# New instruction orders around the five levels of the chunk stage of an RWKV-7 mixer

## The chip, the cores and the metric

The kernel runs on one core of one Trainium2 chip. What is measured is the device time of one execution, in microseconds (us). TensorE multiplies, VectorE and ScalarE work on elements, GpSimd helps them, SyncE issues DMAs. In names of the profile PE is TensorE, PEld its weight loads, DVE VectorE, ACT ScalarE, POOL GpSimd, SP SyncE. Each engine works through its own list of instructions in the written order and waits on semaphores for the others.

## The reference

One layer of a diffusion backbone: norms with modulation, a token mixer of two branches (retention and RWKV-7 time mixing, both in two directions), and a mixture of experts. The change touches the RWKV-7 scan alone, for 8 heads of 64 over 2,304 tokens (256 of context, 2,048 latent), forwards and backwards:

```
def step(s, xt):
    wt, kt, vt, kkt, at = xt[:5]
    sa = jnp.einsum('bhvk,bhk->bhv', s, -kkt)
    s = (s * wt[:, :, None, :] + sa[..., None] * (kkt * at)[:, :, None, :]
         + vt[..., None] * kt[:, :, None, :])
    return s, jnp.einsum('bhvk,bhk->bhv', s, xt[5])
```

## The kernel before

The stage `rwkv_chunks` computes this scan in chunks. A slab is 128 tokens of one direction, of all 8 heads; there are 36 slabs (`SLABS = 2 * NT`), even ones forwards, odd ones backwards. A slab has two halves of 64 tokens: half t=0 comes first in the recurrence, t=1 after it. In a chunk the recurrence is a triangular system, and a slab goes through these parts:

- preparation: `decays` and `learning` (two products in PSUM bank PB1, then a sigmoid each on ScalarE), `running`, `centred`, `exclusive`, `key1`, `key2`, `removal`, `scaled`, `carried` on VectorE, `scale_bk`, `scale_al`, `scale_rho`, `carry` (exponentials) on ScalarE, `bonus`, `alpha`, `rho` on GpSimd; then `pairs` (products of keys, banks XB and TP), `masked` (VectorE copies them to BK), `coupling` (ScalarE, bfloat16 ATb), `turn` (transposes; `turned` copies them out), `bonus` (a small product that leaves as `bo`), `seeds` (VectorE, Xb and TTb) and `inverse_seed` (TensorE adds them into TP and TTP).
- inversion in bfloat16, five levels: `couple(l)` on TensorE makes XB, `levels(l)` on VectorE masks it to Xb, `double(l)` adds products of Xb to TP and TTP, and `copies(l + 1)` on ScalarE copies them to Tb and TTb for the next level. Level 0 needs `copies(0)` of the seed. `inverses` then copies the result to T32 and TT32.
- correction: `errors` (TensorE, then VectorE's Er and, by `rounded_error`, ErH; GpSimd's `residue` gives ImT and `rounded_inverse` TTh), and three rounds `refine(0..2)`, each a product on TensorE and a sum Gr on VectorE. The results stand in banks EB and PB0, for the two halves g of the heads.
- use of the inverse: `values`, `from_state`, `solve`, `outputs` and `state` on TensorE for t=0 and then t=1, with ScalarE's `right_side` (R), `solved` (U) and `outputs` (yo) between them. VectorE's `state` adds to the state H and multiplies it by F to give Hb, which the next slab of that direction reads.

The main loop runs over h. In a round it inverts slab h, prepares slab n = h+1, makes `decays`, `learning` and `running` of slab h+2, and uses slab p = h-1 for t=0 and slab h-2 for t=1. Four orders are written out by hand, one for each engine, in the blocks of `rwkv_chunks`; no scheduler moves anything. A wait is written `wait_ge(S[name], at(name, slab, count))`. SyncE loads slab h+2 in round h and then stores `bo` and the rows `yo`. In round h of the kernel before, TensorE's gaps hold `refine(1)` and `refine(2)` of slab p, while `errors` and `refine(0)` of slab h stand at the round's end, between the transposes of slab n.

## Time and profile before

| | |
|---|---|
| three runs | 4216.29, 4222.51 (median), 4228.59 us |
| the profiled execution's own time | 4209.31 us |
| its span, first to last instruction | 4207.5 us |
| TensorE, VectorE, ScalarE, GpSimd busy | 90%, 55%, 46%, 12% of the span |
| mean granted TensorE clock | 0.952 of 2.4 GHz |
| chunk stage, its levels | 1226 to 2231 us |

Busy times are shares of the whole span, which has stages with other limits; a matmul's duration is modelled and overlaps the next one's, so the distance between the starts of two groups says more of what TensorE has to issue. The granted clock of a stretch is 1.00 (2.4 GHz) or 0.50 (1.2 GHz), or a mean of both. A wait is idle time of an engine, with what ended it.

### The profile page before, as it was taken

How to read it: one execution, taken by the hardware profiler on the slowest of the kernel's cores; microseconds unless marked ns; L12 is line 12 of the kernel's file. 1: busy time of each engine (PE TensorE's matmuls, PEld its weight loads, DVE VectorE, ACT ScalarE, POOL GpSimd, SP SyncE). 2: the span in 40 equal slices, each digit the busy share in tenths (PEclk: the TensorE clock that was granted, in tenths of full speed). 3: DMA queues.
4: the chain of work that ended last, by engine and by line, in shares of the span. 5: the costliest groups of instructions: out<-in, count | busy, mean ns of one | idle time of the engine just before them, and what ended most of it. 6: DMA issues, size and time to landing. Idle time of an engine off the chain costs nothing. (4 is left out here: it accounts for less than half of the span.)

```text
span 4207.5 us, 93593 instructions
## 1 busy us (share of the span) xinstructions
PE 3800.6 (90%) x39634; PEld 3197.0 (76%) x39634; DVE 2296.5 (55%) x3808; ACT 1933.0 (46%) x2958; POOL 520.3 (12%) x563
## 2 busy tenths in 40 slices
PE   7999999999978898998896869899499999999993
PEld 6778878888868888888885757677388888888882
DVE  5533524434347777777775955454554444445445
ACT  5533434434346666666662343333144444444443
POOL 1000000000011221221220313300000000000000
PEclk9999999999989999999997979999599999999996
DMA  7566665555532222222223356553456666656567
GB/s 247 194 185 187 180 191 156 155 153 160 148 117 77 67 71 78 64 74 78 60 62 110 106 181 212 200 182 132 171 210 210 212 210 220 216 210 210 210 216 283
DMA packets 333046, 673.68 MB, mean 160 GB/s; under 512 B 37436, under 2 KB 218276, under 8 KB 314120
## 3 DMA queue, kind: packets, MB, share of 16 engines
q1 hardware_dynamic: 310568, 581.99, 42.2%
q0 software_dynamic: 22112, 86.41, 7.0%
q8 instruction: 279, 4.57, 0.4%
q14 instruction: 87, 0.71, 0.1%
HBM read 525.16 MB, written 143.15 MB: 159 GB/s over the span
## 5 line engine op out<-in xcount | busy, mean ns | idle before, releaser
L112 PE MATMUL fro__acc<-fro__hT_hi,fro__wh 128*128 128x512 f32 (+1 forms) x1608 | 626.1, 389 | 7.5 <-DVE fro__hT_lo L2531 4.6
L113 PE MATMUL fro__acc<-fro__hT_hi,fro__wl 128*128 128x512 f32 (+1 forms) x1608 | 614.0, 382 | 0.0
L114 PE MATMUL fro__acc<-fro__hT_lo,fro__wh 128*128 128x512 f32 (+1 forms) x1608 | 613.7, 382 | 0.0
L2015 DVE TENSOR_TENSOR pre__wl<-fin__raw,pre__wh 128x4096 fp32r<-128x4096 f32 x96 | 424.7, 4424 | 318.0 <-ACT pre__wh L1965 318.0
L2537 DVE TENSOR_TENSOR fro__wl<-prj__w,fro__wh 128x1024 fp32r<-128x1024 f32 x201 | 246.1, 1225 | 640.5 <-ACT fro__wh L2341 640.5
L1965 ACT ACTIVATE pre__wh<-fin__raw 128x4096 fp32r<-128x4096 f32 x96 | 348.6, 3631 | 192.4 <-PE exp__acc L114 192.3
L112 PE MATMUL exp__acc<-pre__wh,exp__xh 128*128 128x512 f32 x1024 | 401.9, 393 | 0.7 <-DVE exp__xl L2020 0.7
L114 PE MATMUL exp__acc<-pre__wl,exp__xh 128*128 128x512 f32 x1024 | 399.5, 390 | 0.0
L113 PE MATMUL exp__acc<-pre__wh,exp__xl 128*128 128x512 f32 x1024 | 399.3, 390 | 0.0
L112 PEld LDWEIGHTS fro__acc<-fro__hT_hi,fro__wh 128*128 128x128 f32 x1608 | 304.6, 189 | 73.8 <-issue 18.3
L113 PEld LDWEIGHTS fro__acc<-fro__hT_hi,fro__wl 128*128 128x128 f32 x1608 | 304.7, 189 | 59.1 <-issue 3.6
L114 PEld LDWEIGHTS fro__acc<-fro__hT_lo,fro__wh 128*128 128x128 f32 x1608 | 304.5, 189 | 58.7
L2351 ACT ACTIVATE fro__zo<-fro__acc 128x512 f32<-128x512 f32 (+1 forms) x136 | 79.6, 585 | 462.4 <-PE fro__acc L114 462.4
L112 PEld LDWEIGHTS exp__acc<-pre__wh,exp__xh 128*128 128x128 f32 x1024 | 192.8, 188 | 42.7 <-DVE pre__wl L2015 2.1
L114 PEld LDWEIGHTS exp__acc<-pre__wl,exp__xh 128*128 128x128 f32 x1024 | 192.6, 188 | 40.8
L113 PEld LDWEIGHTS exp__acc<-pre__wh,exp__xl 128*128 128x128 f32 x1024 | 192.7, 188 | 39.3
L660 DVE TENSOR_TENSOR rwc__Xb<-rwc__XB,rwc__level 128x256 bf16<-128x256 f32 x360 | 136.0, 419 | 145.7 <-PE rwc__XB L833 144.5
L2341 ACT ACTIVATE fro__wh<-prj__w 128x1024 fp32r<-128x1024 f32 x201 | 211.9, 1055 | 0.0
L112 PE MATMUL exp__acc<-pre__wh,exp__hh 128*128 128x512 f32 x512 | 203.5, 397 | 0.0
L114 PE MATMUL exp__acc<-pre__wl,exp__hh 128*128 128x512 f32 x512 | 200.1, 391 | 0.0
L113 PE MATMUL exp__acc<-pre__wh,exp__hl 128*128 128x512 f32 x512 | 199.8, 390 | 0.0
L417 ACT ACTIVATE rwc__Tb<-rwc__TP 128x256 bf16<-128x256 f32 x360 | 119.9, 378 | 50.7 <-PE rwc__TP L843 44.7
(433 smaller groups left out, 8031.9 us busy)
## 6 DMA issues: line engine op xcount, KB each, us to landing
fin__raw<-in_w_x SPq DMA_DIRECT2D x96, 2048.0 KB, 7.5
prj__w<-in_w_z SPq DMA_DIRECT2D x201, 512.0 KB, 4.1
s_zT<-fro__zo SPq DMA_DIRECT2D x128, 256.0 KB, 4.6
fro__wm<-in_w_mod POOLq DMA_DIRECT2D x16, 1024.0 KB, 5.7
mix__gate<-s_zT SPq DMA_DIRECT2D x64, 256.0 KB, 3.6
prj__xin<-in_tokens SPq DMA_DIRECT2D x18, 512.0 KB, 5.3
rwc__kS<-s_kS SPq DMA_DIRECT2D x36, 256.0 KB, 3.2
rwc__kkn<-s_kkn SPq DMA_DIRECT2D x36, 256.0 KB, 3.4
```

The costliest lines, as they stand in the source:

```text
L112: pe.matmul(out, sh, mh, start=first, stop=False)
L113: pe.matmul(out, sl, mh, start=False, stop=False)
L114: return pe.matmul(out, sh, ml, start=False, stop=last)
L417: cp = lambda out, in_, n: act.activation(out, in_, ACT.Copy).then_inc(S[n], 1)
L660: tt(Xb[:, g, :, :], h4(XB[g]), level[:, j % 2, l, None, :].to_broadcast([P, GH, HC]), ALU.mult).then_inc(S["xd"], 1)
L1965: act.activation(wh[s][:, :, :], raw[s][:, :, :], ACT.Copy).then_inc(w_hi, 1)
L2015: ve.tensor_tensor(wl[s][:, :, :], raw[s][:, :, :], wh[s][:, :, :], ALU.subtract).then_inc(w_lo, 1)
L2341: act.activation(wh[s % 3][:, :, :], w[s % 3][:, :, :], ACT.Copy).then_inc(split_hi, 1)
L2351: act.activation(zo[i % 4][:, 0:n], acc[t % 3][:, 0:n], fn).then_inc(kept, 1)
L2537: ve.tensor_tensor(wl[s % 3][:, :, :], w[s % 3][:, :, :], wh[s % 3][:, :, :], ALU.subtract).then_inc(split_lo, 1)
```

## The change

It rewrites the orders of TensorE, VectorE and ScalarE in the main loop. No instruction is added or dropped in a round; the products are the same.

- `errors` and `refine(0)` of a slab move from the end of its own round into the next one: they stand in the gaps of levels 0 and 1, `refine(1)` after `double(1)`, `refine(2)` after `double(2)`, and `values(p, 0)` after `couple(3)`. Each gap of the levels now holds one part.
- `inverse_seed(n)` and `copies(0, n)` move ahead of the loop's turn, before `learning(h + 2)` and the last two transposes.
- TensorE's `bonus` writes bank PB1 instead of XB0 and comes between `double(4)` and `pairs(n, 0)`; `decays` waits for its copy, and `couple(0)` no longer does.
- VectorE's `state` is split in `summed` (the sum H) and `faded` (the product Hb).

```diff
@@ -474,7 +474,7 @@
                 act.wait_ge(S["bonm"], at("bonm", j))
                 if j:
                     act.wait_ge(b_out, 16 * j + START)
-                cp(bo[:, :], XB[0][:, 0:C], "bonc")
+                cp(bo[:, :], PB[1][:, 0:C], "bonc")
...
@@ -529,55 +529,57 @@
                 coupling(0, g)
             for k in range(3):
                 turned(0, k)
+            bonus(0)
+            copies(0, 0)
             decays(1)
...
+                    right_side(h - 1, 0)
                 if inverting:
                     inverses(h)
                 if prepare:
+                    bonus(n)
+                if exists(h - 1):
+                    solved(h - 1, 0)
+                if prepare:
+                    carry(n)
                     coupling(n, 0)
-                if exists(h - 1):
-                    outputs(h - 1, 0)
                 if h + 2 < SLABS:
                     decays(h + 2)
                 if prepare:
+                    turned(n, 0)
                     coupling(n, 1)
-                    for k in range(3):
-                        turned(n, k)
+                if exists(h - 1):
+                    outputs(h - 1, 0)
+                if prepare:
+                    copies(0, n)
                 if h + 2 < SLABS:
                     learning(h + 2)
                 if prepare:
-                    bonus(n)
+                    turned(n, 1)
+                    turned(n, 2)
 
...
@@ -706,47 +710,51 @@
                 if inverting:
                     levels(0, h)
                 if exists(h - 1):
-                    refine(1, h - 1, 0)
-                    refine(1, h - 1, 1)
+                    for g in range(NG):
+                        errors(h - 1, g)
+                        rounded_error(h - 1, g)
                 if prepare:
                     centred(n)
                 if inverting:
                     levels(1, h)
+                if exists(h - 1):
+                    refine(0, h - 1, 0)
+                    refine(0, h - 1, 1)
                 if prepare:
                     exclusive(n)
+                if inverting:
+                    levels(2, h)
+                if exists(h - 1):
+                    refine(1, h - 1, 0)
+                    refine(1, h - 1, 1)
+                if prepare:
+                    key1(n)
+                if inverting:
+                    levels(3, h)
                 if exists(h - 1):
                     refine(2, h - 1, 0)
                     refine(2, h - 1, 1)
                 if prepare:
-                    key1(n)
-                if inverting:
-                    levels(2, h)
-                if prepare:
                     key2(n)
-                if exists(h - 2) and exists(h):
-                    state(h - 2, 1)
-                if inverting:
-                    levels(3, h)
-                if prepare:
                     removal(n)
-                    scaled(n)
-                    carried(n)
                 if inverting:
                     levels(4, h)
                 if prepare:
+                    scaled(n)
+                if exists(h - 2) and exists(h):
+                    summed(h - 2, 1)
+                if prepare:
+                    carried(n)
+                if exists(h - 2) and exists(h):
+                    faded(h - 2, 1)
+                if prepare:
                     masked(n, 0)
-                if exists(h - 1):
-                    state(h - 1, 0)
-                if prepare:
                     masked(n, 1)
                     for g in range(NG):
                         seeds(n, g)
-                if inverting:
-                    for g in range(NG):
-                        errors(h, g)
-                        rounded_error(h, g)
-                    refine(0, h, 0)
-                    refine(0, h, 1)
+                if exists(h - 1):
+                    summed(h - 1, 0)
+                    faded(h - 1, 0)
                 if h + 2 < SLABS:
                     running(h + 2)
...
-                    pe.wait_ge(S["asg"], at("asg", j - 1))
-                if j >= 4:
-                    pe.wait_ge(S["yc1"], at("yc1", j - 4))
+                    pe.wait_ge(S["bonc"], at("bonc", j - 1))
                 for q in range(4):
...
-                pe.wait_ge(S["trc"], at("trc", j, 2))
+                pe.wait_ge(S["asg"], at("asg", j))
+                if j >= 3:
+                    pe.wait_ge(S["yc1"], at("yc1", j - 3))
                 pe.wait_ge(S["bonp"], at("bonp", j))
                 for q in range(4):
-                    m = mm(XB[0][32 * q:32 * q + 32, 0:C], ones32[:, :], bon[:, q, :], start=True, stop=True, skip_group_check=True)
+                    m = mm(PB[1][32 * q:32 * q + 32, 0:C], ones32[:, :], bon[:, q, :], start=True, stop=True, skip_group_check=True)
                 m.then_inc(S["bonm"], 1)
 
             def inverse_seed(j):
@@ -824,7 +832,6 @@
 
             def couple(l, j):
                 if l == 0:
-                    pe.wait_ge(S["bonc"], at("bonc", j))
                     pe.wait_ge(S["trc"], at("trc", j, 3))
                 for g in range(NG):
                     pe.wait_ge(S["tbc"], at("tbc", j, 2 * l + g + 1))
@@ -939,79 +946,80 @@
                 pairs(0, z)
             for k in range(3):
                 turn(0, k)
+            bonus(0)
             pe.wait_ge(low_in[1], 64 + START)
             pe.wait_ge(low_ok, 2 + START)
+            inverse_seed(0)
             decays(1)
             learning(1)
-            bonus(0)
             for h in range(SLABS + 2):
                 p, n, inverting, prepare = h - 1, h + 1, h < SLABS, h + 1 < SLABS
                 if inverting:
-                    inverse_seed(h)
+                    couple(0, h)
+                if exists(p):
+                    errors(p, 0)
+                    errors(p, 1)
+                if inverting:
+                    double(0, h)
                 if exists(h - 2):
                     values(h - 2, 1)
+                if exists(p):
+                    refine(0, p, 0)
+                    refine(0, p, 1)
+                if inverting:
+                    couple(1, h)
+                if exists(h - 2):
                     from_state(h - 2, 1)
                 if inverting:
-                    couple(0, h)
+                    double(1, h)
                 if exists(p):
                     refine(1, p, 0)
                     refine(1, p, 1)
                 if inverting:
-                    double(0, h)
+                    couple(2, h)
                 if exists(h - 2):
                     solve(h - 2, 1)
                 if inverting:
-                    couple(1, h)
+                    double(2, h)
                 if exists(p):
                     refine(2, p, 0)
                     refine(2, p, 1)
                 if inverting:
-                    double(1, h)
-                if exists(h - 2) and exists(h):
-                    state(h - 2, 1)
-                if inverting:
-                    couple(2, h)
+                    couple(3, h)
                 if exists(p):
                     values(p, 0)
-                    from_state(p, 0)
                 if inverting:
-                    double(2, h)
+                    double(3, h)
                 if exists(h - 2):
                     outputs(h - 2, 1)
+                    if exists(h):
+                        state(h - 2, 1)
                 if inverting:
-                    couple(3, h)
-                if exists(p):
-                    solve(p, 0)
-                if inverting:
-                    double(3, h)
                     couple(4, h)
                 if exists(p):
-                    state(p, 0)
-                if h + 2 < SLABS:
-                    decays(h + 2)
+                    from_state(p, 0)
                 if inverting:
                     double(4, h)
                 if prepare:
+                    bonus(n)
                     pairs(n, 0)
                 if exists(p):
-                    outputs(p, 0)
+                    solve(p, 0)
                 if prepare:
                     pairs(n, 1)
                     turn(n, 0)
-                if inverting:
-                    errors(h, 0)
+                if h + 2 < SLABS:
+                    decays(h + 2)
+                if exists(p):
+                    state(p, 0)
+                    outputs(p, 0)
+                if prepare:
+                    inverse_seed(n)
+                if h + 2 < SLABS:
+                    learning(h + 2)
                 if prepare:
                     turn(n, 1)
                     turn(n, 2)
-                if inverting:
-                    errors(h, 1)
-                    refine(0, h, 0)
-                if h + 2 < SLABS:
-                    learning(h + 2)
-                if inverting:
-                    refine(0, h, 1)
-                if prepare:
-                    bonus(n)
 
 
 def rwkv_mix(nc, T):
```

TensorE, the end of a round and the start of the next, before (numbers are those of buffers; slab p's in v_t0 and Gr0, T32 that of slab h):

```order
L859 MATMUL rwc__EB<-rwc__T32,rwc__BK1 64x64 x8
L802 MATMUL rwc__XB0<-rwc__ident,rwc__beta 128x128 x4
L802 MATMUL rwc__XB1<-rwc__ident,rwc__kappa 128x128 x4
L859 MATMUL rwc__PB0<-rwc__T32,rwc__BK1 64x64 x8
L871 MATMUL rwc__EB<-rwc__TTh,rwc__ErH 64x64 x8
L772 MATMUL rwc__PB1<-rwc__aS1,rwc__a2 128x128 x4
L871 MATMUL rwc__PB0<-rwc__TTh,rwc__ErH 64x64 x8
L809 MATMUL rwc__XB0<-rwc__bon,rwc__ones32 32x128 x4
L819 MATMUL rwc__TP0<-rwc__ident2b,rwc__TTb 64x64 x8
L821 MATMUL rwc__TTP<-rwc__TTb,rwc__ident2b 64x256 x2
L819 MATMUL rwc__TP1<-rwc__ident2b,rwc__TTb 64x64 x8
```

and now:

```order
L827 MATMUL rwc__TP0<-rwc__ident2b,rwc__TTb 64x64 x8
L829 MATMUL rwc__TTP<-rwc__TTb,rwc__ident2b 64x256 x2
L827 MATMUL rwc__TP1<-rwc__ident2b,rwc__TTb 64x64 x8
L829 MATMUL rwc__TTP<-rwc__TTb,rwc__ident2b 64x256 x2
L778 MATMUL rwc__PB1<-rwc__aS1,rwc__a2 128x128 x4
L808 MATMUL rwc__XB0<-rwc__ident,rwc__beta 128x128 x4
L808 MATMUL rwc__XB1<-rwc__ident,rwc__kappa 128x128 x4
L840 MATMUL rwc__XB0<-rwc__Tb,rwc__ATb 64x64 x8
L840 MATMUL rwc__XB1<-rwc__Tb,rwc__ATb 64x64 x8
L866 MATMUL rwc__EB<-rwc__T32,rwc__BK1 64x64 x8
L866 MATMUL rwc__PB0<-rwc__T32,rwc__BK1 64x64 x8
L850 MATMUL rwc__TP0<-rwc__Xb,rwc__TTb 64x64 x8
```

The two products `errors` (T32 with BK1) stood between the transposes, with `refine(0)` (TTh with ErH) and `bonus` behind them; now seeds, `learning` and two transposes stand together, `couple(0)` follows them, and `errors` comes after it.

VectorE, from level 1 on, before (Xb are the levels, Gr the sums of `refine`):

```order
L660 TENSOR_TENSOR rwc__Xb<-rwc__XB0,rwc__level 128x256
L660 TENSOR_TENSOR rwc__Xb<-rwc__XB1,rwc__level 128x256
L613 TENSOR_TENSOR rwc__D2<-rwc__D,rwc__sg 128x512
L673 TENSOR_TENSOR rwc__Gr0<-rwc__EB,rwc__TT32 128x256
L673 TENSOR_TENSOR rwc__Gr0<-rwc__PB0,rwc__TT32 128x256
L598 SCALAR_TENSOR_TENSOR rwc__kd<-rwc__av,rwc__kka0 128x512
L660 TENSOR_TENSOR rwc__Xb<-rwc__XB0,rwc__level 128x256
L660 TENSOR_TENSOR rwc__Xb<-rwc__XB1,rwc__level 128x256
L609 TENSOR_TENSOR rwc__kd<-rwc__kd,rwc__kS0 128x512
L682 TENSOR_TENSOR rwc__H1<-rwc__EB,rwc__Hb1 64x256 x2
```

and from level 2 on, now:

```order
L662 TENSOR_TENSOR rwc__Xb<-rwc__XB0,rwc__level 128x256
L662 TENSOR_TENSOR rwc__Xb<-rwc__XB1,rwc__level 128x256
L675 TENSOR_TENSOR rwc__Gr1<-rwc__EB,rwc__TT32 128x256
L675 TENSOR_TENSOR rwc__Gr1<-rwc__PB0,rwc__TT32 128x256
L600 SCALAR_TENSOR_TENSOR rwc__kd<-rwc__av,rwc__kka1 128x512
L662 TENSOR_TENSOR rwc__Xb<-rwc__XB0,rwc__level 128x256
L662 TENSOR_TENSOR rwc__Xb<-rwc__XB1,rwc__level 128x256
L675 TENSOR_TENSOR rwc__Gr1<-rwc__EB,rwc__TT32 128x256
L675 TENSOR_TENSOR rwc__Gr1<-rwc__PB0,rwc__TT32 128x256
L611 TENSOR_TENSOR rwc__kd<-rwc__kd,rwc__kS1 128x512
```

`refine(2)` of slab p (the Gr rows ahead of `kd<-kd,kS`) stood ahead of level 2, and stands now behind level 3.

## Rows read from the trace of the kernel before

**Rows 1.** five stretches of the chunk stage: us, busy (x) by engine, TensorE clock, DMA share, GB/s.
```profile
1302.80:2187.60 884.80, 796.35 (x21582) 721.53 (x21584) 665.15 (x1459) 568.36 (x1148) 183.52 (x186) 0.96 0.25 72
1733.39:1760.69 27.30, 24.67 (x702) 22.45 (x704) 21.46 (x48) 18.32 (x38) 5.91 (x6) 1.00 0.27 76
1760.69:1788.41 27.72, 25.08 (x702) 22.54 (x704) 21.37 (x49) 18.27 (x38) 5.92 (x6) 1.00 0.26 75
1499.38:1529.68 30.30, 27.67 (x706) 25.08 (x704) 21.56 (x48) 18.42 (x38) 5.93 (x6) 0.89 0.24 68
1498.90:1505.70 6.80, 6.80 (x120) 5.91 (x116) 2.31 (x4) 2.12 (x5) 0.00 (x0) 0.50 0.86 245
```

**Rows 2.** waits of TensorE, 1300 to 2200 us: total us, times, longest.
```profile
PE rwc__EB L871 <- DVE rwc__ErH L669: 50.5, 32, 1.6
PE rwc__EB L919 <- DVE rwc__Gr L673: 14.7, 25, 0.9
PE rwc__TP L843 <- DVE rwc__Xb L660: 8.1, 26, 0.4
PE rwc__XB L833 <- ACT rwc__Tb L417: 4.1, 18, 0.4
```

**Rows 3.** timeline of TensorE at a slab's end: start, us, operation, idle before.
```profile
1754.79 0.68 PE L859 MATMUL rwc__EB<-rwc__T,rwc__BK 64*64 64x64 f32 x16
1755.40 0.66 PE L802 MATMUL rwc__XB<-rwc__ident,rwc__beta 128*128 128x128 f32 x4
...
1756.42 0.68 PE L859 MATMUL rwc__PB<-rwc__T,rwc__BK 64*64 64x64 f32 x16
1758.67 0.31 PE L871 MATMUL rwc__EB<-rwc__TTh,rwc__ErH 64*64 64x64 bf16 x8 [1.56 <-DVE rwc__ErH L669]
```

**Rows 4.** timeline of TensorE at the first level.
```profile
1735.84 0.44 PE L833 MATMUL rwc__XB<-rwc__Tb,rwc__ATb 64*64 64x64 bf16 x16
1736.11 0.66 PE L871 MATMUL rwc__EB<-rwc__Gr,rwc__Er 64*64 64x64 f32 x16
1736.61 0.63 PE L871 MATMUL rwc__PB<-rwc__Gr,rwc__Er 64*64 64x64 f32 x16
```

**Rows 5.** timeline of VectorE in the same slab.
```profile
1736.19 0.75 DVE L660 TENSOR_TENSOR rwc__Xb<-rwc__XB,rwc__level 128x256 bf16<-128x256 f32 x2 [1.58 <-PE rwc__XB L833]
1736.87 0.41 DVE L673 TENSOR_TENSOR rwc__Gr<-rwc__EB,rwc__TT 128x256 f32<-128x256 f32 x1
1737.29 0.43 DVE L673 TENSOR_TENSOR rwc__Gr<-rwc__PB,rwc__TT 128x256 f32<-128x256 f32 x1
...
1744.56 2.23 DVE L688 TENSOR_TENSOR rwc__Hb<-rwc__H,rwc__F 64x256 f32<-64x256 f32 x2
...
1748.72 0.69 DVE L637 TENSOR_TENSOR rwc__beta<-rwc__bb,rwc__e_bk 128x512 f32<-128x512 f32 x1
...
1754.68 0.85 DVE L688 TENSOR_TENSOR rwc__Hb<-rwc__H,rwc__F 64x256 f32<-64x256 f32 x2
1755.56 1.29 DVE L645 TENSOR_TENSOR rwc__BK<-rwc__TP,rwc__quad 128x512 f32<-128x512 f32 x2
```

**Rows 6.** timeline of ScalarE around its two table loads.
```profile
1739.35 1.28 ACT L440 ACT_TABLE_LOAD   x1
1740.64 0.63 ACT L440 ACTIVATE rwc__e_bk<-rwc__D 128x512 f32<-128x512 f32 x1
1741.30 0.66 ACT L417 ACTIVATE rwc__Tb<-rwc__TP 128x256 bf16<-128x256 f32 x2
...
1756.06 0.60 ACT L423 ACTIVATE rwc__sg<-rwc__PB 128x512 f32<-128x512 f32 x1
```

**Rows 7.** timeline of GpSimd in the same slab.
```profile
1745.06 1.45 POOL L385 TENSOR_TENSOR rwc__AR<-rwc__kkn,rwc__e_al 128x512 f32<-128x512 f32 x1
...
1751.66 1.42 POOL L395 TENSOR_TENSOR rwc__ImT<-rwc__ident,rwc__T 128x256 f32<-128x256 f32 x2 [3.57 <-ACT rwc__T L417]
```

**Rows 8.** timeline of SyncE's queue: an issue.
```profile
1733.97 1.59 SPq L326 DMA_DIRECT2D s_bonus<-rwc__bo  x1
```

More of the change, by code:

```diff
@@ L537, in _ @@
                 if inverting:
[L538 removed]
+                    copies(1, h)
                 if exists(h - 2):
@@ L673, in refine, with summed, faded @@
                 tt(Gr[j % 2][:, g, :, :], h4(RB[g]), TT32[:, g, :, :], ALU.add).then_inc(S["gd"], 1)
-            def state(j, t):
+            def summed(j, t):
+                d = j % 2
+                ve.wait_ge(S[f"sm{t}"], at(f"sm{t}", j))
+                for o in range(2):
+                    r = side(o)
+                    ins = tt(H[d][r, :, :], EB[r, 0:256].rearrange("p (q c) -> p q c", q=4), Hb[d][r, :, o, :], ALU.add)
+                ins.then_inc(S[f"hadd{t}"], 1)
+            def faded(j, t):
                 d = j % 2
                 u, k = (j, 1) if t == 0 else (j + 2, 0)
-                ve.wait_ge(S[f"sm{t}"], at(f"sm{t}", j))
-                hb = Hb[d][:, :, :, :]
-                for o in range(2):
-                    r = side(o)
-                    ins = tt(H[d][r, :, :], EB[r, 0:256].rearrange("p (q c) -> p q c", q=4), hb[r, :, o, :], ALU.add)
-                ins.then_inc(S[f"hadd{t}"], 1)
                 ve.wait_ge(S["fex"], at("fex", u))
```

23 lines of the change are left out of this document (7 added, 16 removed).

## The prediction

> **What bounds the kernel now.** I read the page first: TensorE is busy 90% of the span, and the chunk stage, where the change lies, is 1,000 us of the 4,207.5. Nothing outside it is edited, so all that follows is one number: how long a slab takes. The table of stretches gives it. The 31 slabs between the scan at 1302.80 and the one at 2187.60 take 884.80 us, 28.54 each. Undisturbed slabs take 27.30 and 27.72, at a granted clock of 1.00; a disturbed one takes 30.30, at a mean of 0.89 [rows 1]. So 27.5 us is the slab at full clock, and 28.54 − 27.5 = 1.04 us a slab, 32 us over the 31, is what falls of the clock cost.
>
> What stops TensorE? The list of its waits, over 900 us or 31.5 slabs: 50.5 us (32 times, up to 1.6) for ErH, 14.7 for Gr before the state, 8.1 for Xb, 4.1 for Tb, together 77.4 or 2.5 us a slab [rows 2]. The timeline shows the first: `errors` starts at 1756.42 and issues in about 0.61 (the distance from 1754.79 to 1755.40), and `refine(0)` starts at 1758.67, so TensorE issues nothing for 1.6 us; VectorE is at `masked` and `seeds`, and comes to Er only then [rows 3]. It also shows where the clock falls: from 1498.90 to 1505.70 it is 0.50 [rows 1], less than a us behind `refine(0)` of that slab. I take the wait for what brings the clock down, though most slabs with the wait keep their clock: 32 us by 2.8 a fall (30.30 − 27.5) are 11 or 12 slabs of 31.
>
> VectorE is busy 21.46 of 27.30 us, ScalarE 18.32, GpSimd 5.91 [rows 1]: none is full, but each answers in its written order, and that order sets when it answers.
>
> **What the change removes.** Nothing of work: 702 matmuls a slab before and after. TensorE's part is 27.30 less its idle time. By the spacing of the groups' starts I count 23.8 us of issue a slab; the modelled busy time, with its tails, is 24.67 [rows 1], so 23.8 to 24.7. A perfect order would give 2.6 to 3.5 us a slab, and 31 × 3 = 93 us is the most that the stage can return at full clock.
>
> The 1.6 us for ErH go: `errors` of slab p is issued behind `couple(0)`, VectorE makes Er and ErH directly behind the level (1.4 us of work), and `double(0)` and `values` (1.6 us of issue together) lie between. The 0.5 us for Gr before `state(h-2, 1)` goes too, since that part stands after level 3 now.
>
> **What it adds: I walk one round, t=0 at `couple(0)`.** TensorE issues without a stop to the end of `refine(2)` at about 8.95: `couple` 0.27 and one half of a `refine` 0.50 [rows 4], `double` 0.5 plus a filler each. Four waits stand behind that.
>
> (a) `couple(3)` waits for Tb. ScalarE, after `copies(2)`, has a load of exp's table, 1.28, and e_bk, then Tb starts 1.95 after the load's start (1739.35 to 1741.30) [rows 6]: 0.1 to 0.2 us lost.
>
> (b) `values(p, 0)` writes PB0, which VectorE still reads in `refine(2)`, and VectorE does that behind level 3. From the first level's rows: `couple` at 1735.84 [rows 4], Xb at 1736.19, Gr at 1736.87 and 1737.29, each 0.42 [rows 5]. So the last Gr ends 1.87 after the `couple`, TensorE resumes 0.1 later, and has issued 0.27 by then: 1.6 us, or 1.5 less what (a) has already taken. This is a new wait as long as the one removed; before, `refine(2)` was answered ahead of level 2 and hid behind `double(1)`. Queued behind it are `double(3)`, and behind that ScalarE's `copies(4)`.
>
> (c) `pairs(n, 0)` waits for `scaled`. Fillers as above put level 4's Xb at 14.8; 0.68 later beta starts, beta and kappa are 0.6 to 0.69 each (1748.72) [rows 5], so kappa ends at 16.8, and TensorE is through `double(4)` and `bonus` at 16.6: 0.2 us; 0.45 where GpSimd is in `rho` and holds VectorE.
>
> (d) `inverse_seed` for g=1 waits for a chain over two engines. VectorE, from kappa on, has `summed` 0.9, `carried` 0.35 and `faded` 0.85 (1754.68) [rows 5] and starts `masked` at 18.9; then masked(0) 1.29 (1755.56) [rows 5], ATb 0.4, the sigmoid table's load 1.28, sg 0.6 (1756.06) [rows 6], v_t 0.6, ATb 0.4, seeds 0.6, the last ones counted like Gr's 0.42 and sg's 0.6: 24.1. TensorE, with `pairs`, `solve`, a transpose, `decays`, `state` and `outputs` of about 1 us each but for the transpose's 0.5, comes at 23.2 and has 0.25 to issue for g=0: 0.5 to 0.7 us. Then (e) `couple(0)` of the next slab waits for the last `turned`: ScalarE has yo, two Tb, av, then two copies of 0.5 behind the transposes: 0.8 us.
>
> Sum: 23.8 + 0.15 + 1.55 + 0.2 + 0.5 + 0.8 = 27.0, and 27.9 if GpSimd is in VectorE's way in (c) and (d). The row for that: the two Hb products take 2.23 us at 1744.56, beside GpSimd's AR of 1.45 at 1745.06, and 0.85 at 1754.68, with GpSimd idle [rows 5, 7]. Now `faded(h-2, 1)` comes at about 18.0, beside ImT and TTh, which before began at 1751.66, just behind T [rows 7]. By the rows it costs between nothing and 1.4 us; I take 0.4, as ImT's pair is nearly over by then, plus 0.25 for beta. Half of that reaches the round's end: 27.6.
>
> The Trainium skill, SBUF — State Buffer, section "SBUF: two separate sides", says VectorE with two SBUF inputs and GpSimd share a port pair as an exclusive lock, and the loser waits for the whole instruction. The trace agrees in kind, 2.23 beside 0.85. By that rule each of the two Hb products waits for one GpSimd instruction, and the sum would be 27.9.
>
> The table loads stay two a slab. For the one in (d) ScalarE starts it without waiting for TensorE. The Trainium skill, ScalarE: Activation LUTs, section "What ACT_TABLE_LOAD costs", puts a switch at about 2.66 us with a drain; the row here is 1.28 us with the next activation 1.29 behind it. By the page's figure chain (d) and the slab would be 1.4 longer, 29.0; the row decides.
>
> SyncE's queue: loads of slab h+2, the store of `bo` and two of `yo` keep their order. `bo` is made about 10 us earlier in its round and its store, at 1733.97 in the profile [rows 8], follows the loads, with over 10 us until `bo` is written again: no cost; if the cover went, ScalarE would stop in front of U. The split of `state` and the bank of `bonus` cost nothing by themselves (same instructions, and PB1 is free between yo and `decays`). Start and end of the stage: one more couple of answers in a row at the end, 0 to 4 us.
>
> **Sum.** At full clock 27.6 against 27.5: nothing, within 0.4 either way, or ±12 us over the 31. What remains is the clock. If it no longer falls, the stage gains 31 × (28.54 − 27.6) = 29 us. From the profiled execution's own 4209.3 that is 4180; the three runs' median lies 13 above that execution (4222.5), and so I say 4193.
>
> Does the clock still fall? The new longest stop is 1.5 us instead of 1.6, between `refine(2)` and `values`, where the old one lay between `errors` and `refine(0)`. A fall followed the old one in 11 or 12 of 31 slabs, and did not in the others; I take a stop that is a tenth shorter to be followed by few or none. This is the weakest step, and no row here shows a stop of that length by itself.
>
> **The rivals.**
> - Same: the wait (b) brings the clock down as often as the old one did. Slab 27.6 + 1.04 = 28.64: 4212 in the profile's terms, 4225 for the median. For it: the stop's length is nearly the same. Chance 0.26.
> - Slower: VectorE is the pacemaker of the round. If GpSimd's ImT and TTh hold both Hb products for their length, `faded` takes 2.2 as at 1744.56 [rows 5], masked(0) and all of chain (d) come 1.4 later, the slab is 28.3 at full clock, and the longer stop in front of `inverse_seed` keeps the clock falling as before, 29.3. Then 4209 + 31 × 0.8 = 4234, the median 4247. It decides from `faded` at about 1.6 us on. Against it: ImT's first half is over when `faded` begins. Chance 0.22.
> - Faster by much more: (b) is shorter than I count, the parts fit, slab 26.9: 4158, the median 4171. It needs VectorE to answer `refine(2)` before level 3, which its order excludes. Chance 0.07, inside "faster".
>
> **Numbers.** The likeliest case, clock restored and the slab unchanged, has 0.45 and its own range is 4178 to 4206; with the one above, faster has 0.52, same 0.26, slower 0.22. 0.3%, 13 us, is about what a measurement of this kernel can tell from no change. The range reaches from the case above it, 4165, into the slower one, 4242, and leaves 2 in 10 out.
>
> **What would show it.** In the profile of the changed kernel: ErH gone from TensorE's waits; instead `values` (PB after Gr) with 1.3 to 1.7 us a slab, XB (`couple`) after ScalarE's kappa_t with 0.5 to 1.0, TP of the seeds after TTb with 0.3 to 0.8; scans 27.2 to 28.0 apart; a clock of 1.00 in the stage instead of 0.96. A clock still at 0.96, or a `faded` of two us beside ImT, would make it wrong.

## The result, and the profile after

The changed kernel is slower: 4265.8 us median (4259.1 to 4272.6, four runs) against 4223.6 (4216.3 to 4228.6) for the kernel before on the same chip, a ratio of 1.010, with a 95% interval of 1.008 to 1.013. The prediction said 4193 and held faster for likelier than not, so it was wrong in its sign, and the time lies above its range, which ended at 4242. One of the ten executions of e1 below was in a slower state (4333.7 us); its ratio leaves it out.

First the stretches of the changed kernel, with the columns of [rows 1]: the 31 slabs, one undisturbed slab, a disturbed one, and a piece within that one.

```profile
1301.02:2239.74 938.72, 808.87 (x21572) 745.05 (x21571) 632.62 (x1458) 561.64 (x1147) 196.24 (x186) 0.91 0.24 69
1851.36:1878.67 27.31, 23.75 (x699) 21.87 (x698) 20.47 (x47) 17.84 (x38) 6.26 (x6) 1.00 0.26 75
1481.82:1515.64 33.82, 29.63 (x705) 27.36 (x705) 20.44 (x48) 18.24 (x38) 6.54 (x6) 0.82 0.21 61
1498.00:1508.00 10.00, 10.00 (x209) 9.16 (x206) 4.82 (x12) 4.23 (x10) 5.71 (x6) 0.53 0.02 3
```

The undisturbed slab takes 27.31 us where [rows 1] had 27.30 and 27.72: at full clock the new order is as long as the old one. But the mean slab is 938.72 / 31 = 30.28 against 28.54. The clock of the 31 slabs is 0.91 instead of 0.96; by the trace's clock records TensorE falls to half clock (1.2 GHz) 23 times in them, for 177.5 us in all, where the kernel before had 11 falls and 68.3 us.

The waits of TensorE, 1300 to 2200 us, in the columns of [rows 2]:

```profile
PE rwc__PB L891 <- DVE rwc__Gr L675: 40.7, 30, 1.4
PE rwc__XB L840 <- ACT rwc__kappa_t L417: 23.5, 30, 0.8
PE rwc__TP L827 <- DVE rwc__TTb L657: 13.9, 29, 0.5
PE rwc__PB L878 <- issue: 8.5, 8, 2.3
PE rwc__EB L878 <- issue: 7.6, 8, 1.9
PE rwc__TTP L855 <- issue: 6.4, 5, 1.7
PE rwc__XB L840 <- issue: 5.6, 8, 0.8
PE rwc__TP L827 <- issue: 5.2, 12, 0.6
```

The 50.5 us for ErH of [rows 2] are gone. The first three rows are the waits that the prediction called (b), (e) and (d). The rows with "issue" come to 46.9 us with the smaller ones not shown, against 11.3 before: TensorE stood still and waited for nothing that the profile shows. One of them, in the timeline of TensorE (a slab's level 2):

```profile
1429.94 0.22 PE L855 MATMUL rwc__TTP<-rwc__TTb,rwc__Xb 64*64 64x64 bf16 x2
1431.91 0.25 PE L855 MATMUL rwc__TTP<-rwc__TTb,rwc__Xb 64*64 64x64 bf16 x4 [1.74 <-issue]
1431.97 0.79 PE L878 MATMUL rwc__EB<-rwc__Gr,rwc__Er 64*64 64x64 f32 x14
```

The stop is inside one group of small products of `double(2)`, with no semaphore between its instructions. I took from the trace all distances over 0.4 us between the starts of two neighbouring matmuls that no semaphore explains: 37 of them, 43.2 us, against 14 and 12.1 us before (a stop beside a wait can be counted either way, so such sums hold to within 3 us). Most are inside a group. They come back at a fixed distance in the program: those that end at 1494.3, 1554.9, 1617.1, 1678.2, 1739.0 and 1799.9 are 1,388 matmuls apart each, about two slabs. The queue that brings the program itself (its row, 1300 to 2200 us: packets, MB, share) moves 16 KB a packet:

```profile
q8 instruction: 164, 2.69, 1.3%
```

These stops are waits for code: 35 of the 37 end 1.2 to 1.6 us behind the end of a packet of this queue, where only 7 in 100 of all the matmuls start at that distance from one, and all 14 stops of the kernel before do so too. The packets themselves take as long as before (median 1.0 us), so it is not their own transfer that became longer. What competes for the DMA engines at that time is seen in SyncE's queue, the loads of slab h+2 and the first store behind them:

```profile
1422.83 0.59 SPq L322 DMA_DIRECT2D rwc__kS<-s_kS  x1
...
1426.55 0.51 SPq L322 DMA_DIRECT2D rwc__rrk<-s_rrk  x1
1427.10 0.50 SPq L326 DMA_DIRECT2D s_bonus<-rwc__bo  x1
```

The loads wait for the last transpose of slab n. In the kernel before that stood ahead of the wait for ErH, `learning`, `bonus` and the seeds, and the loads were issued beside these, the first 5.4 us ahead of `couple(0)`; their bytes moved from about 4 us ahead of it to 3 us behind it, so into level 0. Now `couple(0)` follows the last transpose (at 1422.38 here) and the first large load is issued 0.45 us behind it, so the bytes move 2 to 9 us behind it, beside levels 0 to 2, where TensorE issues many small bfloat16 products.

### The profile page after: what moved, and what is told of

It is laid out like the page before. It is cut to its first block and busy times, and to the rows that moved or that the text cites. A ratio compares the mean times of both kernels' runs of the same rounds, so it can differ in the third digit from the quotient of the medians.

```text
span 4270.7 us, 93593 instructions
## 1 busy us (share of the span) xinstructions
PE 3818.2 (89%) x39634; PEld 3227.3 (76%) x39634; DVE 2262.2 (53%) x3808; ACT 1926.2 (45%) x2958; POOL 533.5 (12%) x563
```

## The experiments

All times are medians of a kernel's runs, all ratios against the kernel before on the same chip, where its median lay between 4213.7 and 4223.6 us; so compare kernels by their ratios. "Slab" is the mean of the 31 slabs of the profile in us, "half clock" the length of all falls to 1.2 GHz that begin in them, "late code" the sum of the distances described above.

| run | median us | ratio (95%) | slab | half clock | late code |
|---|---|---|---|---|---|
| before | 4223.6 | | 28.54 | 68.3 | 12.1 |
| after | 4265.8 | 1.010 (1.008 to 1.013) | 30.28 | 177.5 | 43.2 |
| e1 refine(2) answered early | 4206.8 | 0.999 (0.997 to 1.001) | 28.62 | 64.9 | 41.3 |
| e2 transposes early | 4223.9 | 1.002 (1.000 to 1.004) | 28.93 | 143.4 | 37.9 |
| e3 both | 4176.4 | 0.991 (0.988 to 0.994) | 27.96 | 68.3 | 44.2 |
| e4 before, errors early | 4170.1 | 0.991 (0.988 to 0.994) | 27.36 | 10.2 | 29.4 |
| e5 after, late loads | 4212.5 | 1.000 (0.998 to 1.001) | 28.44 | 88.7 | 9.3 |
| e6 before, loads and stores beside levels 0 to 2 | 4249.4 | 1.009 (1.006 to 1.013) | 29.81 | 112.6 | 13.3 |
| e7 e4, late loads | 4139.6 | 0.982 (0.979 to 0.985) | 26.59 | 3.4 | 0 |
| e8 e3, late loads and more | 4127.9 | 0.980 (0.977 to 0.983) | 26.20 | 51.2 | 7.1 |
| e9 before, late loads | 4166.1 | 0.987 (0.984 to 0.990) | 27.28 | 3.4 | 0 |
| e10 e7, loads beside levels 0 to 2 | 4156.9 | 0.985 (0.982 to 0.988) | 27.16 | 27.3 | 10.9 |
| e11 e5, loads beside levels 3 and 4 | 4206.4 | 0.998 (0.996 to 1.000) | 28.45 | 99.0 | 7.7 |
| e12 e8, faded behind seeds | 4105.1 | 0.973 (0.969 to 0.976) | 25.45 | 3.4 | 3.3 |
| e13 e9, about 0.45 us more work a slab | 4265.1 | 1.012 (1.009 to 1.014) | 30.30 | 191.2 | 0 |
| e14 e1, late loads | 4165.1 | 0.988 (0.985 to 0.991) | 27.36 | 23.9 | 8.5 |

**e1 to e3: the two new stops of the changed kernel.** e1 lets VectorE answer `refine(2)` ahead of level 3, which takes stop (b) away:

```diff
                     key1(n)
-                if inverting:
-                    levels(3, h)
                 if exists(h - 1):
                     refine(2, h - 1, 0)
                     refine(2, h - 1, 1)
+                if inverting:
+                    levels(3, h)
```

> The changed kernel with one edit: on VectorE the two sums of refine(2) of slab p stand ahead of level 3 instead of behind it. Theory A (the stop in front of values(p, 0), 1.4 us in the trace after, is what the clock's falls follow): the stop is gone, an undisturbed slab goes from 27.3 to 26.0 us and the stage's clock from 0.91 to 0.98 or more; 31 slabs of 30.28 become some 26.3 each, 4266 - 123 = about 4140 us. Theory B (the falls follow the new order of the products, whatever the stop): the slab loses 1.3 us, the clock stays at 0.91, 4266 - 40 = about 4225 us.

Measured: 1.1% less than the changed kernel by the ratios, and half clock from 177.5 to 64.9 us: the stop costs much more than its own 1.36 us a slab, by the falls that follow it. The late code stays (41.3). Part of the gain is lost at the next place: `pairs(n, 0)` now waits 19.6 us in all for kappa, up to 1.7, since VectorE comes to beta while GpSimd is in `rho`.

e2 puts the last two transposes and their copies ahead of `learning`, on TensorE and ScalarE, against stop (e):

```diff
-                if h + 2 < SLABS:
-                    learning(h + 2)
                 if prepare:
                     turn(n, 1)
                     turn(n, 2)
+                if h + 2 < SLABS:
+                    learning(h + 2)
```

> The changed kernel with one edit on TensorE and ScalarE: the last two transposes of slab n and their copies stand ahead of learning(h + 2), so couple(0) no longer waits for the copy kappa_t. The stop in front of values(p, 0) is left. Theory A: the falls stay nearly as they are, since that stop stays; the undisturbed slab loses the 0.8 us wait, 27.3 to 26.5, and the kernel comes to about 4266 - 25 = 4240 us with a clock of 0.91. Theory B: the clock moves with the order of the products at the slab's end; if it comes back to 0.96 or more, about 4190 us.

> The changed kernel with both edits: refine(2) answered ahead of level 3 on VectorE, and the last two transposes with their copies ahead of learning(h + 2). Theory A: undisturbed slab 27.3 - 1.3 - 0.8 = 25.2 us, unless VectorE, busy 20.5 us of it, or the seeds' wait takes some back (then 25.6), clock 0.98 or more: about 4266 - 31 x 4.8 = 4117 us. Theory B: clock 0.91, about 4200 us.

e2 gains 0.8% on the changed kernel and e3 1.9%, the sum of the two parts. That is more than the whole loss of 1.0%: without the two stops the changed order is faster than the kernel before, although its loads stand where the change has them and the late code stays (37.9 and 44.2 us). So the late code is a cost that all three still carry.

**e4: the part of the change that pays, in the old order.** The kernel before with VectorE's Er and ErH of the first half ahead of the seeds; nothing on TensorE moves.

```diff
                     masked(n, 1)
-                    for g in range(NG):
-                        seeds(n, g)
                 if inverting:
-                    for g in range(NG):
-                        errors(h, g)
-                        rounded_error(h, g)
+                    errors(h, 0)
+                    rounded_error(h, 0)
+                if prepare:
+                    for g in range(NG):
+                        seeds(n, g)
+                if inverting:
+                    errors(h, 1)
+                    rounded_error(h, 1)
```

> The kernel before with one edit: on VectorE errors and rounded_error for g=0 stand ahead of the seeds instead of behind them, so that TensorE's stop in front of refine(0) is 0.5 us instead of 1.6. All products stay in their old order. Theory A: the clock's falls (0.96 in the stage) go with the stop, and the slab loses another 1.1 us less what the later seeds cost: 31 x (28.54 - 26.5) = 63, about 4160 us at a clock of 1.00. Theory B: the slab loses 1.1 us and the clock stays 0.96: about 4190 us.

Measured: 0.991. What the large change was to do about ErH is to be had by this alone, and half clock falls from 68.3 to 10.2 us. But the late code rises from 12.1 to 29.4 us, although TensorE's order and the place of the loads are those of before (first large load 4.7 us ahead of `couple(0)`, their bytes again 4 us ahead of it to 3 us behind it). For TensorE only the stop for ErH at the slab's end is shorter. So more late code does not need loads that have moved.

**e5: the loads.** The changed kernel, where SyncE issues the six large loads (kS to rrk) of slab h+2 behind the stores, and only once `decays(h + 2)` is through. They then run beside the end of the round.

```diff
                 if exists(h - 2):
                     store_rows(h - 2, 0)
+                if h + 2 < SLABS:
+                    sp.wait_ge(S["um"], at("um", h + 2))
+                    load_names(h + 2)
```

> The changed kernel with one edit on SyncE: six of the eight loads of slab h+2 (kS to rrk) wait for decays(h + 2), late in the round, instead of running during levels 0 to 2. Theory C (TensorE's stops inside a group of matmuls, 43 us in 900 in the changed kernel against 12 before, are code that arrives late because its transfers stand behind these loads): the stops fall to 15 us or less, and the clock's falls that follow them go too; 4266 - 30 - 15 = about 4220 us. Rival D (the code is late wherever many small matmuls follow each other, whatever the loads do): stops stay at 35 to 45 us and the time within 10 us of 4266.

```profile
1302.20:2183.76 881.56, 775.29 (x21579) 714.03 (x21578) 634.09 (x1457) 558.00 (x1148) 194.07 (x186) 0.95 0.27 73
```

The late code falls from 43.2 to 9.3 us and half clock to 88.7, and the 31 slabs take 57.2 us less (938.72 − 881.56); the time is 1.0% less. So loads at that place cost the changed kernel 1.0%. Whether this is its loss against the kernel before, e9 has to say, where the kernel before gets the same edit.

**e6: the same loads, moved in the kernel before.** They wait for `couple(0, h)` too, so that they meet the levels.

```diff
                         sp.wait_ge(S[n], at(n, h))
+                    sp.wait_ge(S["xm"], at("xm", h, 2))
```

> The kernel before with one edit on SyncE: the eight loads of slab h+2 wait also for couple(0, h), so that they run during levels 0 to 2, some 4 us later than before. Orders of all engines as before. Theory C: stops inside groups rise from 12 to some 30 or 40 us in 900, with more of the clock's falls; 4222 + 25 to 45 = about 4255 us. Rival D: nothing changes, 4215 to 4225 us.

Slower by 0.9%, but not by late code, which stays at 13.3 us. The waits of ScalarE and of TensorE, 1300 to 2200 us, show another cause:

```profile
ACT rwc__yo L418 <- DMA s_y<-rwc__yo: 25.7, 23, 2.4
...
PE rwc__XB L834 <- ACT rwc__Tb L418: 27.1, 27, 2.3
```

The stores of yo are queued behind the loads, ScalarE waits to write yo again, and Tb comes late behind it. So this run doesn't show that the place of the loads beside the levels makes code late by itself; e10 asks again, without the late stores.

**e9, e7, e10, e11: where the loads may stand.** e9 is the kernel before with e5's edit, e7 is e4 with it. e10 lets e7's six loads start earlier, behind `couple(0, h)` and the stores:

```diff
-                    sp.wait_ge(S["um"], at("um", h + 2))
+                    sp.wait_ge(S["xm"], at("xm", h, 2))
```

and e11 lets e5's start behind `couple(3, h)`:

```diff
-                    sp.wait_ge(S["um"], at("um", h + 2))
+                    sp.wait_ge(S["xm"], at("xm", h, 8))
```

> The kernel before with the six loads of slab h+2 behind decays(h + 2), nothing else. Theory C (code for TensorE arrives late because the loads are ahead of it): the 12 us of stops inside groups go, the stop for ErH and the falls that follow it stay: 4219 - 12 = about 4205 us. Rival D: unchanged, within 5 us.

> The kernel before with VectorE's errors for g=0 ahead of the seeds (4170 us by itself, with 29 us of stops inside groups and an undisturbed slab of 26.7) and with the six loads behind decays(h + 2). Theory C: the stops fall to 10 us or less: about 4150 us. Rival D: 4170 us as without it.

> The kernel of e7 (before, with errors for g=0 ahead of the seeds, 4140 us, no stops inside groups) with its six loads started behind couple(0, h) instead of behind decays, and behind the stores of the slab, so that no store is late as in e6. Theory C: stops of 20 us or more return, as the loads run beside levels 0 to 2, which are many small matmuls: about 4170 us. Rival E (e7's gain has another cause than the loads' place in the round, such as the order of loads and stores): 4140 us.

> The kernel of e5 (changed, six loads behind decays, 4212 us, 9 us of stops) with its six loads started behind couple(3, h) instead. They run beside levels 3 and 4. Theory C (any place among small matmuls makes the code late): stops of 25 us or more, about 4240 us. If only levels 0 to 2 matter: 4212 us.

Of e9 the 31 slabs, one slab, and TensorE's longest wait, 1300 to 2200 us:

```profile
1302.34:2148.06 845.72, 763.41 (x21582) 694.33 (x21584) 662.97 (x1458) 566.62 (x1148) 183.49 (x186) 1.00 0.28 76
1629.21:1656.35 27.14, 24.46 (x702) 22.26 (x704) 21.30 (x48) 18.22 (x38) 5.91 (x6) 1.00 0.28 75
```

```profile
PE rwc__EB L882 <- DVE rwc__ErH L680: 53.0, 34, 1.6
```

The expectation of a smaller gain missed. The wait for ErH is there in every slab, as long as in [rows 2], and yet the clock is 1.00, with one fall in 31 slabs. The theory that this stop by itself brings the clock down falls with it. e7 adds 0.5% to that.

e9 also corrects the reading of e5. Late loads take 1.3% off the kernel before and 1.0% off the changed one, so with them the changed order is still slower, by 1.2% (0.9995 / 0.9872). At full clock the two slabs are alike, 27.14 to 27.47 us in e9 and from 27.15 us in e5; the difference is 15 falls of 88.7 us in e5 against one of 3.4 us. The place of the loads is thus a cost in both kernels, and not by itself what made the change lose.

In e10 the first large load is issued 0.5 us behind `couple(0)`, as in the changed kernel, and the late code comes back only to 10.9 us; theory C wanted 20 or more. So in the old order loads beside levels 0 to 2, even together with a shorter stop for ErH, do not give 43 us. What else in the changed order makes so much of it is open. e11 loses none of e5's gain (late code 7.7): loads beside levels 3 and 4 hardly cost anything.

**e13: why the same stop is followed by a fall in one kernel and not in another.** e9, and `decays` computes two of its four products twice.

```diff
-                for q in range(4):
+                for q in (0, 1, 0, 1, 2, 3):
```

> The kernel before with the late loads (as the run with late loads alone), and `decays` computes two of its four products twice: two more 128x128 float32 matmuls a slab, about 0.45 us by the spacing of the others, ahead of `double(4)`. Results are unchanged; nothing else moves, and the wait for ErH of 1.8 us (start to start) stays in every slab. With late loads alone one fall of the clock followed these 31 stops, and the slabs were 27.14 to 27.26 us. Theory W (whether the stop is followed by a fall depends on when it comes, so on how long a slab is, and not on late code): the falls come back, 7 to 14 of them, mean slab 28.2 to 28.9, time 4195 to 4220. Rival X (the falls in the kernel before came from late code beside the stop): code still isn't late, at most 2 falls, mean slab 27.65 to 27.8, time 4179 to 4186.

```profile
1299.19:2238.51 939.32, 855.33 (x21700) 776.45 (x21700) 665.82 (x1458) 569.74 (x1148) 183.44 (x186) 0.90 0.25 68
1661.60:1692.22 30.62, 27.90 (x704) 25.25 (x700) 21.41 (x48) 18.34 (x38) 5.91 (x6) 0.89 0.24 67
```

This is the clearest result of the study. 0.45 us more work a slab makes it 30.30 instead of 27.28 us and the kernel 2.5% slower, with no late code and the same wait for ErH. In 27 of the 31 slabs (30.5 to 30.8 us long) the clock falls 1.4 to 1.9 us behind the stop's end; the four others take 27.8. So a stop of 1.8 us is followed by a fall if it comes at one moment and not if it comes at another, and the length of the slab, which sets when the next stop comes, decides between 1 and 27 falls. Theory W said 7 to 14 falls and missed their number. The likely reason, not tested by itself, is what a fall does: it lengthens its slab by 2.8 us, and at that length the next stop is followed by a fall again (falls in neighbouring long slabs begin 30.72 us apart). The run also limits what e9 proves: with a slightly longer slab the old order with late loads loses more (1.012) than the changed one with them (e5, 1.000).

**e14: both causes out of the changed kernel.** e1 and e5 together.

> The changed kernel with two edits at once: VectorE answers `refine(2)` ahead of level 3, and the loads of slab h+2 come late. It leaves stops (d) of 0.5 and (e) of 0.8 us and removes (b) and the late code. Theory (the changed order's loss is the stop (b) with the falls behind it, and the late code): half-clock time below 20 us in 31 slabs against 177.5, mean slab 26.6 to 27.0, time 4150 to 4170. Rival (the falls move to the two stops left): 50 us or more at half clock, mean slab 27.5 or more, time 4180 or more.

```profile
1302.74:2150.81 848.07, 752.13 (x21579) 692.76 (x21578) 659.05 (x1457) 557.63 (x1148) 203.29 (x186) 0.99 0.28 75
```

4165 us, and the clock back at 0.99: the stop (b) and the place of the loads together hold nearly all of the half clock (23.9 us are left of 177.5). But half clock was to be below 20 us, and the slab is 27.36, more than the 26.6 to 27.0 expected. The reason is a new stop of up to 1.7 us, which 5 of the 7 falls follow. It is in TensorE's waits and in one slab of VectorE and GpSimd:

```profile
PE rwc__XB L806 <- DVE rwc__kappa L651: 38.8, 25, 1.7
```

```profile
1674.91 1.70 DVE L650 TENSOR_TENSOR rwc__beta<-rwc__bb,rwc__e_bk 128x512 f32<-128x512 f32 x1
1676.53 1.21 DVE L651 TENSOR_TENSOR rwc__kappa<-rwc__kd,rwc__e_bk 128x512 f32<-128x512 f32 x1
```

```profile
1674.78 1.29 POOL L400 TENSOR_TENSOR rwc__AR<-rwc__rS,rwc__e_rho 128x512 f32<-128x512 f32 x1
1676.43 1.90 POOL L406 TENSOR_TENSOR rwc__ImT<-rwc__ident,rwc__T 128x256 f32<-128x256 f32 x2 [0.37 <-ACT rwc__T L428]
```

Beta takes 1.70 us where [rows 5] have 0.69. GpSimd's rho ends at 1676.07, and beta 0.54 us behind that. The Trainium skill, SBUF — State Buffer, section "SBUF: two separate sides", has VectorE with two SBUF inputs and GpSimd exclude each other for a whole instruction; these rows agree in kind.

**e8 and e12: the best orders found.** e8 is e3 with the late loads, and keys and exponentials moved so that beta isn't held: `key1` behind `centred`, `key2` behind `exclusive`, `scale_rho` ahead of `copies(4)`. e12 puts `faded(h-2, 1)` behind the seeds as well:

```diff
-                if exists(h - 2) and exists(h):
-                    faded(h - 2, 1)
                 if prepare:
                     masked(n, 0)
                     masked(n, 1)
                     for g in range(NG):
                         seeds(n, g)
+                if exists(h - 2) and exists(h):
+                    faded(h - 2, 1)
```

> The changed kernel with refine(2) answered ahead of level 3, the last transposes ahead of learning(h + 2), key1 and key2 of slab n behind centred and exclusive and scale_rho ahead of copies(4) (so that GpSimd is done before scaled), and the six loads behind decays(h + 2). Theory A with C: undisturbed slab 25.5 us, clock 0.98 or more, stops inside groups 10 us: 4266 - 31 x 4.5 = about 4125 us. If only theory A holds: 4155 us. If a new wait of VectorE (20.5 us busy of 25.5) takes its place: 4170 us.

> The kernel of e8 with faded(h - 2, 1) behind the seeds on VectorE, so that masked(n, 0), ATb, the table load and the seeds come 0.9 us earlier or more. The stop in front of inverse_seed, 0.75 us, after which the clock fell 15 times in e8, goes, and TensorE's seed for g=1 waits less. Theory A: slab 25.3 to 24.9 at full clock, falls 3 or fewer: about 4128 - 21 - 12 = 4095 us. If VectorE becomes the pacemaker through summed(h - 1, 0) and running: 4125 us.

Of e12 the 31 slabs and one slab, and TensorE's waits, 1300 to 2100 us:

```profile
1296.73:2085.70 788.97, 740.79 (x21586) 685.91 (x21582) 629.74 (x1457) 563.10 (x1148) 184.33 (x186) 1.00 0.30 81
1600.80:1626.03 25.23, 23.67 (x706) 21.79 (x702) 20.27 (x48) 17.91 (x38) 5.94 (x6) 1.00 0.29 77
```

```profile
PE rwc__TP L860 <- DVE rwc__Xb L673: 20.2, 31, 0.7
PE rwc__TP L837 <- DVE rwc__TTb L668: 15.1, 31, 0.5
PE rwc__PB L901 <- DVE rwc__Gr L686: 8.6, 32, 0.3
```

e12 takes 4105.1 us (4095 expected), 2.7% less than the kernel before and 3.7% less than the changed one (0.9725 / 1.0101). No stop over 0.7 us is left to a semaphore, and TensorE is busy 23.67 of 25.23 us. e8 lacks only the last edit: its 15 falls (51.2 us) all follow the stop before and within `inverse_seed`, and its slabs without half clock take 25.1 to 26.2 us.

## Why the prediction was wrong

The sum for a slab at full clock came out nearly right; what failed lies outside it. First the terms of that sum.

- **Wait (b)**: predicted 1.5 us, measured 40.7 / 30 = 1.36. VectorE does `refine(2)` behind level 3, and TensorE stands until the last Gr. VectorE's and TensorE's timelines of the changed kernel:

```profile
1861.82 0.76 DVE L662 TENSOR_TENSOR rwc__Xb<-rwc__XB,rwc__level 128x256 bf16<-128x256 f32 x2 [0.83 <-PE rwc__XB L840]
1862.49 0.41 DVE L675 TENSOR_TENSOR rwc__Gr<-rwc__EB,rwc__TT 128x256 f32<-128x256 f32 x1
1862.82 0.41 DVE L675 TENSOR_TENSOR rwc__Gr<-rwc__PB,rwc__TT 128x256 f32<-128x256 f32 x1
...
1867.54 1.04 DVE L639 TENSOR_TENSOR rwc__beta<-rwc__bb,rwc__e_bk 128x512 f32<-128x512 f32 x1
...
1870.96 0.84 DVE L692 TENSOR_TENSOR rwc__Hb<-rwc__H,rwc__F 64x256 f32<-64x256 f32 x2
1871.83 1.29 DVE L647 TENSOR_TENSOR rwc__BK<-rwc__XB,rwc__quad 128x512 f32<-128x512 f32 x2
```

```profile
1861.47 0.44 PE L840 MATMUL rwc__XB<-rwc__Tb,rwc__ATb 64*64 64x64 bf16 x16
1863.29 0.27 PE L891 MATMUL rwc__PB<-rwc__v_t,rwc__BK 64*64 64x64 f32 x1 [1.38 <-DVE rwc__Gr L675]
```

- **Waits (d) and (e)**: predicted 0.5 and 0.8, measured 13.9 / 29 = 0.48 and 23.5 / 30 = 0.78. (a) and (c) don't appear among the waits: 0.15 and 0.2 predicted, so these two terms were too large.
- **The slab at full clock**: predicted 27.6 (27.0 to 27.9), measured 27.31. The prediction's own numbers give about 27.3: half of 0.4 and 0.25 on top of 27.0, and not the whole. The slip is worth 9 us over the 31 slabs, toward a faster forecast, and doesn't touch the miss.
- **The table loads**: 1.28 us each, as [rows 6] had it, with the next activation right behind. ScalarE's timeline:

```profile
1873.15 0.42 ACT L417 ACTIVATE rwc__ATb<-rwc__BK 128x256 bf16<-128x256 f32 x1 [0.75 <-DVE rwc__BK L647]
1873.59 1.28 ACT L423 ACT_TABLE_LOAD   x1
1874.88 0.60 ACT L423 ACTIVATE rwc__sg<-rwc__PB 128x512 f32<-128x512 f32 x1
```

- **GpSimd in VectorE's way**: one of two instructions took longer in every slab. In the 13 slabs like this one `faded` took 0.84, since ImT ended half a microsecond before, and beta 1.02 to 1.05 beside rho, 0.35 more than in [rows 5], where 0.25 was allowed. In the other 18 beta took 0.68 and `faded` 1.16 to 1.30, up to 0.46 more, where 0.4 was allowed. GpSimd's rows here:

```profile
1866.75 1.27 POOL L389 TENSOR_TENSOR rwc__AR<-rwc__rS,rwc__e_rho 128x512 f32<-128x512 f32 x1
1868.81 1.63 POOL L395 TENSOR_TENSOR rwc__ImT<-rwc__ident,rwc__T 128x256 f32<-128x256 f32 x2 [0.79 <-ACT rwc__T L417]
```

Rho ends at 1868.02 and beta at 1868.58, 0.56 us behind it. The rival "slower" had the right sign and 4247 us, but its mechanism did not carry it: `faded` never came near the 1.6 us from which it decides. The rival "same", that (b) brings the clock down as often as the old stop did, describes the falls behind (b) well; what it lacked are the others.

Two steps failed.

**"I take a stop that is a tenth shorter to be followed by few or none."** The prediction called it its weakest step, and said that most slabs with the wait keep their clock, without asking why. In the changed kernel the clock fell 23 times instead of 11, for 177.5 us instead of 68.3. Sorted by the stops over 0.6 us that TensorE had in the 4 us before a fall or at its start:

| what stood before the fall | falls | us at half clock |
|---|---|---|
| the stop (b) alone | 7 | 47.8 |
| late code, without (b) | 6 | 64.8 |
| late code, then (b) | 6 | 51.2 |
| the short stops around `inverse_seed` | 4 | 13.7 |

The falls behind late code alone are long partly because the next (b) lies within most of them, so the column is no clean split. The fall in the last row of the first fence (clock 0.53 from 1498 to 1508) is of the third kind: late code of 1.81 us ended at 1494.3, and the clock fell during the wait (b) behind it. So (b), with or without late code, was followed by 13 falls in 31 slabs, where 10 followed the old stop; few or none was wrong, and a stop of 1.4 us is long enough. e9 and e13 show what decides: between 1 and 27 falls follow the same stop of 1.8 us, with about 0.45 us more in the slab. In both orders falls are rare where these stops are short or gone (e7 and e12, one each). e1 takes (b) away and brings half clock to 64.9 us, e5 most of the late code and brings it to 88.7, e14 both and brings it to 23.9. Each edit also shifts when the stops that are left come, which by e13 matters as much, so these differences are not the clean price of each cause.

**"SyncE's queue: ... keep their order ... no cost."** The order within the queue was looked at, and not the code of TensorE, whose lateness was put at nothing. It stopped TensorE 43.2 us in the changed kernel against 12.1 before, and 12 of the 23 falls have it before them. Issuing the loads late takes nearly all of it away in each order (e5, e9, e7). That the loads moved from the round's end to behind `couple(0)` is a part of it at most: e4 has 29.4 us with the loads where they were, e10 only 10.9 us with the loads where the change has them. In the rows of before this cost could be seen, since its waits have rows with "issue" (up to 1.8 us at the longest), but not its size after the change.

The sum by parts, an estimate: a fall costs about 0.41 us for each us at half clock (2.8 us in 6.8, from [rows 1]), so 109 us more of it cost 45; late code 31 more; the full-clock slab 31 × (27.31 − 27.5) = −6. That is 70 against the 53.9 measured in the 31 slabs (938.72 − 884.80), so parts overlap, for instance where a stop for code stands in place of a wait for VectorE. The split between them is therefore rough.

Open: what beside the loads makes the changed order's code late (e4, e6, e10), and why a fall follows at one moment and not at another, which was shown only by its effect. I found nothing in the profile of before that would have foretold how many falls a changed slab has, only that stops of this length make them possible. The Trainium skill, TensorE: Matmul & The Clock Gate, section "Part 1: The HAM clock gate (the "warmup" mystery)", has the chip's monitor run freely beside the program, so that the same kernel meets it at another phase each time. That the moment of a stop decides agrees with e9 and e13. That it differs from one execution to the next isn't seen there: the four times of e13 lie within 0.2%.

## What to carry to other kernels

Look in a profile for stops of TensorE with no releaser inside a group of matmuls, and whether they end at a fixed distance behind a packet of the instruction queue. Where they do, try issuing large loads at another place: it gave 1.3% in the kernel before without touching a compute engine (e9). Give such an edit to both kernels before calling it the cause of their difference; e5 alone looked like the whole loss, and e9 took that back.

A stop of TensorE of 1.4 to 1.8 us in a repeated round can be followed by a fall that costs 2.8 us more, but only at some moments, so a comparison of two orders that both have such stops says little of the orders: e9 and e13 differ by about 0.45 us of work and 3.0 us a slab. Remove the stops first (e12: none over 0.7 us, clock 1.00), then compare: as far as each was taken here, the new order then gives 0.973 (e12) and the old one 0.982 (e7).

## What the runs showed of the hardware

- TensorE stood up to 2.6 us with no semaphore, mostly inside a group of matmuls, every 1,388 matmuls or at some of these distances. 35 of 37 such stops of the changed kernel end 1.2 to 1.6 us behind the end of a 16 KB packet of the instruction queue. They went from 43.2 us in 31 slabs to 9.3 when six loads of 256 KB each were issued later (e5), and to 0 in e9 and e7.
- Half clock followed stops of 1.4 us (the wait (b)) to 1.8 us (start to start, ErH), late code of up to 2.6 us, and in e8 a stop of 0.75 us with another of 0.76 right behind it. Behind a stop alone it came up to 2.3 us after the stop's end (e5).
- The same stop of 1.8 us in 31 slabs was followed by 1 fall (e9, slabs without half clock of 27.14 to 27.47 us) or by 27 (e13, about 0.45 us of matmuls more).
- VectorE's beta, a product of two SBUF inputs, took 0.68 us by itself, and beside GpSimd's rho 1.04 in the changed kernel and 1.70 in e14.
